# Three weight tiles of a transformer layer, each loaded by a transfer of 120 partitions and one of 8

## What was changed

Tiles 40, 80 and 120 are each loaded by two transfers: one of partitions 0 to 119, which counts on the slot's semaphore, and one of partitions 120 to 127, which counts on a new semaphore, `rest_in`. TensorE waits for both before it uses such a tile. Slots, order and data are the same.

```diff
+EASED = (40, 80, 120)
+EASED_ROWS = P - P // 16
...
+        rest_in = sem("rest_in")
...
                 elif kind == "x":
                     sp.dma_start(raw[:, slot, :], x_by_quarter[n]).then_inc(slot_in[slot], 16)
+                elif n in EASED:
+                    sp.dma_start(raw[0:EASED_ROWS, slot, :], weights[n][0:EASED_ROWS]).then_inc(slot_in[slot], 16)
+                    sp.dma_start(raw[EASED_ROWS:, slot, :], weights[n][EASED_ROWS:]).then_inc(rest_in, 16)
                 elif n < TILES - 1:
                     sp.dma_start(raw[:, slot, :], weights[n]).then_inc(slot_in[slot], 16)
...
                     pe.wait_ge(slot_in[SLOT[load]], 16 * LANDINGS[load])
+                    if u // 2 in EASED:
+                        pe.wait_ge(rest_in, 16 * (EASED.index(u // 2) + 1))
```

## The computation

```python
h = _rmsnorm(x, norm_mix[i])
y = _forgetting_attention(h, fox_w_in[j], fox_b_f[j], fox_w_out[j])
x = x + y
h = _rmsnorm(x, norm_ffn[i])
x = x + _swiglu(h, ffn_w_gate_up[i], ffn_w_down[i])
return _rmsnorm(x, final_norm)

def _swiglu(h, w_gate_up, w_down):
    gu = h @ w_gate_up
    g, u = gu[..., :D_FF], gu[..., D_FF:]
    return (jax.nn.silu(g) * u) @ w_down
```

## Where the time went without the edit

| what | before |
|---|---|
| median of 3 executions | 557.56 us (557.23 to 558.33) |
| the profiled execution's own time | 557.72 us |
| its span on the slowest core (3) | 556.0 us |
| spans of the 8 cores | 549.8 to 556.0 us |
| TensorE busy (matmuls) | 434.5 us, 78% |
| queue q1, all loads and stores | 181.87 MB, 96.1% of 16 engines' span |
| HBM over the span | 327 GB/s |
| chain that ended last | DMA 64%, PE 30% |

### Its profile

How to read it: one execution, slowest core, us unless ns; L and a number is a source line. 1 busy time by engine, 2 the same in 40 slices (tenths; PEclk the granted TensorE clock), 3 DMA queues, 4 the chain that set the end, 5 groups by cost and what they waited for, 6 DMA issues and landing times.

```text
span 556.0 us, 5016 instructions; the slowest of 8 cores (549.8 to 556.0 us)
## 1 busy us (share of the span) xinstructions
PE 434.5 (78%) x2134; PEld 187.0 (34%) x2134; DVE 43.8 (8%) x71; ACT 83.5 (15%) x145; POOL 57.6 (10%) x61
## 2 busy tenths in 40 slices
PE   2999999699999999977776766767776576765774
PEld 0263556577554444322222222222221121211222
DVE  0602433300000000000000000000000000000001
ACT  3403444433112011100000000000000000000000
POOL 3010466544010000000000000000000000000000
PEclk9999999799999999989999999999999999999998
DMA  8999999999999999999999999999999999999961
GB/s 241 341 340 338 338 344 332 337 340 347 341 339 330 341 344 342 342 337 344 344 335 346 344 340 348 336 332 344 347 342 343 331 339 345 342 344 341 340 221 44
DMA packets 25942, 182.19 MB, mean 328 GB/s; under 512 B 3008, under 2 KB 3520, under 8 KB 4032
## 3 DMA queue, kind: packets, MB, share of 16 engines
q1 hardware_dynamic: 25920, 181.87, 96.1%
HBM read 181.33 MB, written 0.52 MB: 327 GB/s over the span
## 4 chain that ended last, share of the span: by engine, by line
DMA 64%; PE 30%; ACT 2%; POOL 2%; SPq 1%; issue 1%; DVE 1%; POOLq 0%; DVEq 0%
DMA raw<-weights 64%; PE ps L648 12%; PE ps L823 5%; PE ps L833 3%; PE ps L740 2%; PE ps L654 2%; POOL xs_lo L292 2%; PE ps L667 1%; PE ps L776 1%; PE ps L780 1%; PE ps L778 1%; PE ps L763 0%; ACT xs_hi L344 0%; PE ps L751 0%; SPq L253 0%
## 5 line engine op out<-in xcount | busy, mean ns | idle before, releaser
L648 PE MATMUL ps<-raw,h_stat 128*64 128x512 f32 x768 | 183.4, 607 | 51.9 <-DMA raw<-weights 50.6
L648 PE MATMUL ps<-raw,aT 128*64 128x512 f32 x352 | 85.0, 603 | 45.6 <-DMA raw<-weights 44.8
L648 PEld LDWEIGHTS ps<-raw,h_stat 128*64 128x64 f32 x768 | 50.1, 137 | 158.6 <-issue 73.9
L648 PEld LDWEIGHTS ps<-raw,aT 128*64 128x64 f32 x352 | 22.5, 136 | 102.6 <-DMA raw<-weights 52.7
L292 POOL TENSOR_TENSOR xs_lo<-raw,xs_hi 128x512 fp32r<-128x512 f32 x32 | 44.8, 1416 | 54.2 <-ACT xs_hi L344 54.2
L459 ACT ACTIVATE rows<-ps,root 128x512 f32<-128x512 f32 x22 | 15.1, 687 | 187.0 <-PE ps L648 187.0
L298 POOL TENSOR_TENSOR wide<-res,cols_sb 128x256 f32<-128x256 f32 x4 | 2.5, 613 | 369.7 <-DVE res L526 369.7
L654 PEld LDWEIGHTS ps<-fold,rows 128*128 128x128 f32 x240 | 29.3, 193 | 25.9 <-issue 23.5
L654 PE MATMUL ps<-fold,rows 128*128 128x64 f32 x240 | 33.4, 283 | 0.7 <-ACT rows L480 0.7
L682 PE MATMUL ps<-raw,gate_w 128*4 128x512 f32 x32 | 15.2, 636 | 10.2 <-DMA raw<-x_turned 10.2
L625 DVE TENSOR_TENSOR aT<-ps,wide 128x256 f32<-128x256 f32 x11 | 4.7, 424 | 234.3 <-PE ps L654 234.3
(11 more groups left out here) (99 smaller groups left out, 230.8 us busy)
## 6 DMA issues: line engine op xcount, KB each, us to landing
raw<-weights SPq DMA_DIRECT2D x163, 1024.0 KB, 33.5
raw<-x_turned SPq DMA_DIRECT2D x4, 1024.0 KB, 12.4
raw<-x_by_quarter SPq DMA_DIRECT2D x4, 1024.0 KB, 33.9
raw<-weights SPq DMA_DIRECT2D x2, 512.0 KB, 29.0
res<-x_own SPq DMA_DIRECT2D x1, 512.0 KB, 4.8
out<-wide SPq DMA_DIRECT2D x4, 128.0 KB, 2.1
masks_sb<-masks SPq DMA_DIRECT2D x1, 384.0 KB, 17.0
cols_sb<-cols SPq DMA_DIRECT2D x1, 58.0 KB, 1.9
```

The source lines that it names most:

```text
L648: ins = nc.tensor.matmul(ps[half(b), bank, :], stat[:, first + b, :], block_of(u, b, BANK), start=start, stop=stop, skip_group_check=True)
```

## Expected

The prediction took the weight stream as the bound, its end hanging on one lone DMA engine. Easing it gained 1.5 to 2.6 us on core 3, 1 to 2 on core 2; 2.3 us off 557.56 gave 555.3 us, range 553.4 to 557.8.

## On the chip

Change in run time: +2.0%.

The kernel with the change took 568.56 us (median of 4, 566.53 to 570.34), beside 557.39 us for the kernel before (median of 4, 556.88 to 558.33): a ratio of 1.0197, 95% interval 1.016 to 1.0235. The forecast was 555.3 us, with 553.4 to 557.8 as its range. In some executions, of whatever kernel, the cores of one die have a lower granted clock and take some per cent longer; the ratios leave those out, and where a profile is such an execution, the other die is read.

A forecast was written before the change was run, and what follows sets the result against it.

The forecast's parts named there:

- The kernel is bound by its weight stream: Core 3, 300 to 500 us: all sixteen DMA engines busy at 341 GB/s, TensorE busy only 137 of 200 us.
- The change moves no byte less ... 24 x 0.385 = 9.2 us ... 3 x 0.385 = 1.15 us: Three cut tiles: 24 rows, 9.2 us, come off the last engine; eight others each get three rows, 1.15 us, by assumption.
- Three more issues and six more waits are nothing: At the three cut tiles, the added issues and waits cost nothing beside transfers that queue ahead.
- 15 engines for 120 rows and 8 for 8: Cut transfers use the largest number of engines up to 16 dividing their rows; from the Trainium skill, not yet shown.
- If the trailing engine is the last one, it no longer sets the end: Stream end, core 3: the second engine sets the end, 543.3 us becoming about 540.7 or 541.8, gaining 1.5 to 2.6 us.
- The rival: Stream end: one of the eight engines given rows trails, ending 1.15 us later, 558.7 us; chance of slower 0.09.
- The slowest core counts: Across cores: core 2, as long as core 3, gains only 1 to 2 us; 2.3 us taken from 557.56.

## Looking back

### Why the prediction was wrong

The forecast was 555.3 us, 2.3 us faster, because one DMA engine ends the weight stream alone and 24 rows of 8 KB would be taken off it. Measured were 568.56 us, 11.2 us slower.

**The main cause of the 2%: a tile loaded by a transfer of fewer than 128 partitions slows all of the core's DMA engines while it runs.** At each of the three tiles the stream of the slowest core fell from 341 GB/s to between 172 and 246 for some 9 us, with all sixteen engines still busy, and only a part came back afterwards. The three together took 8.7 us by the GB/s of the slowest core, and 7.2 us in the mean of the eight cores, by how much later the tiles behind them landed. The mean span of the eight cores went from 553.4 us (11 executions of the kernel before, taken beside the experiments) to 561.9 us (4 executions of the change), 8.5 us more. With only the transfer of 120 partitions, the other 8 left out, the kernel took 565.17 us, which is still 1.23% more (0.74% to 1.72%); cut into 112 and 16 partitions the tiles cost 1.09%, into 64 and 64 1.61%. The same tiles cut into two halves of columns, over all 128 partitions, cost nothing that the time shows (ratio 1.0004, 0.9963 to 1.0044).

Point by point:

- "The kernel is bound by its weight stream": right. The lost transfer time came out as lost time: 7.2 us of it and 8.5 us of span in the mean core.
- "The change moves no byte less ... 24 x 0.385 = 9.2 us ... 3 x 0.385 = 1.15 us": **this is the step that failed.** It priced the cut transfers by the rate of whole ones, 0.385 us a row, and put what they do to the rows of other engines at nothing. Eight rows a tile were moved as said, but meanwhile a row took 762 ns in the mean on all engines, from 285 to 288 us on the slowest core. The rate of 341 GB/s was measured on transfers of 128 partitions only; nothing in the profile before showed one of fewer in the stream.
- "Three more issues and six more waits are nothing": right for these. The cut into columns has the same issues and waits as the change, and its time is that of the kernel before within 0.4%.
- "15 engines for 120 rows and 8 for 8": right. The queue moved 25941 packets beside 25920, 21 more: at each of the three tiles 15 + 8 parts, each with a packet for its semaphore, in place of 16.
- "If the trailing engine is the last one, it no longer sets the end": the condition was false, on all eight cores. The transfer of 120 partitions has no part for the last engine, and at tiles 80 and 120 its trailing part was as far behind as the tile before (on the slowest core 10.1 us at tile 79, 9.5 at tile 80, 11.4 at tile 119, 10.7 at tile 120). The last engine ran 7.9 us ahead of the median instead at tile 81, and one other engine was still alone for the last 6 us. So even without the dips the trailing engine would have had no row less; no run shows an easing without the dips. How long one engine stands alone was mis-sized too: on core 3 before, the last part of the last transfer lands at 545.8 us and the next to last at 540.7, which is 5.0 us alone, where the prediction took at most 2.6 us, from the landing at 543.3 us in the chain of waits. As that engine wasn't eased, this had no part in the result.
- The rival, another engine trails and the end comes 1.15 us later (558.7 us): half right in its condition, and a tenth of the loss in its price. Another engine trailed on all eight cores. On five of them the last of the added rows lands 0.3 to 0.4 us after the trailing part of its tile, which fits a trailing engine that got them, at 0.385 us a row; on the other three, the slowest core among them, it got none.
- "The slowest core counts": right, and it made the loss larger. In the four executions the slowest and fastest cores were 9.8 us apart, against 5.0 us before (means over the executions), so the time grew by 11.2 us where the mean core grew by 8.5.

What stays open is why such a transfer is slow. It isn't the number of engines (with 112, 120 and 104 rows, dealt to 16, 15 and 13, all show it), nor the number of transfers, nor late issues: with 120 partitions alone the issue was one instruction as before. Nor were rows cut into smaller packets: with 120 alone the queue moved 25893 packets, 27 fewer than before, which is the 24 rows and 3 semaphore packets that fell away. In the dip of 64 and 64 nine of ten rows took 543 to 619 ns, 1.8 to 2.0 times the 309 ns that half of the rows took before. That would fit two engines that take turns at one place, which is a guess that no run shows. Whether the partitions written or the addresses read make the rows collide wasn't tried, nor whether a core dips when the other seven load whole tiles. That the change costs more than its 120-partition transfer alone (1.0197 against 1.0123) would fit the added rows on eight engines, but the intervals overlap.

### What to carry to other kernels

Before one engine is to be relieved, find out which one trails: the semaphore increments of a transfer that leaves an engine out tell whether the trailing one is it. A rate read from whole transfers is no price for transfers of another shape; in a stream bound by DMA, try one cut tile and look at GB/s beside the DMA share. Where a tile has to come in two parts, cut its columns and keep all 128 partitions: in this kernel that lost 0.3 us a tile, where the row cut of the change lost 2.3 to 2.6 us.

### What the runs showed of the hardware that was not expected

- The DMA share doesn't show the slow-down: 1.00 at 172 GB/s and 1.01 at 410 GB/s on the same core 12 us later. An engine whose row takes 762 ns is as busy as one whose row takes 320 ns.
- The 384 ns a row of the steady stream is a mean of unlike rows: half took no more than 309 ns, and 5% over 700 ns. After a dip nearly all took about 314 ns.
- 341 GB/s wasn't the ceiling: after the dips the rate reached 410 to 429 GB/s, two to three tiles came at about 2.5 us each in the mean of the eight cores, and then a tile took 2.9 us or more again.
- One engine of sixteen falls behind the others in the course of the kernel before: on the slowest core 3.6 us behind the median at tile 39, 11.0 us at tile 160 and 8.0 us at tile 163. It isn't the same one on every core, if the same eight engines carry the small transfers on all: with the change, on cores 0, 1, 2, 3 and 5 it is among the eight that carry the small transfer (whose last part lands 0.3 to 0.4 us after the trailing part of the large one at tiles 80 and 120), on cores 4, 6 and 7 it is not (the last part lands 0.5 to 4.7 us before it).
